# Sums of squares of the tokens: ScalarE on token-major copies in place of TensorE products, and eight matmuls on zeros instead of four

## The edit

Both token sets are also loaded token-major, 128 tokens on the partitions and 2048 features each: `memtok` (new input, 2 MB in two transfers) right after the first 7 weight tiles, and `xtok` (2 MB in two transfers; it is loaded a second time later, as before) after weight tile 11, over the first. ScalarE squares each half in place and adds up along the row, at units 9, 11, 20 and 21. The products on TensorE, their waits and the diagonals on VectorE are gone. A one-column matmul at unit 21 copies sums of the core's own 64 tokens to the upper 64 partitions. The small load `wg2` is issued after tile 18 instead of tile 14, since its place is now in use until then. The number of matmuls on zeros ahead of unit 0 goes from 4 to 8.

```diff
-WARM_UP = 4
+WARM_UP = 8
...
+        tok_place = na_place[:]
+        tok = (squares[:], following(tok_place, "tok_1", [P, D]))
...
 # sync
             for n in range(4, RAW_SLOTS):
                 load(n)
+            for t in range(NT):
+                sp.dma_start(tok[t], memtok[t]).then_inc(m_tok[t], 16)
             for n in range(RAW_SLOTS, TILES):
                 if n < RAW_SLOTS + 4:
                     i = n - RAW_SLOTS
                     sp.wait_ge(mT_lo, 2 * i + 2)
-                    sp.wait_ge(m_gram, i + 1)
                     sp.dma_start(stage[:, 1024 * i:1024 * (i + 1)], xT[i]).then_inc(xT_landed[i], 16)
                 load(n)
-                if n == 14:
+                if n == RAW_SLOTS + 4:
+                    for t in range(NT):
+                        sp.wait_ge(m_summed, t + 1)
+                        sp.dma_start(tok[t], xtok[t]).then_inc(x_tok_early[t], 16)
+                if n == 18:
+                    sp.wait_ge(x_summed, 1)
                     sp.dma_start(wg2, wg2s.rearrange("p (d c) -> p d c", d=2)).then_inc(wg2_landed, 16)
...
 # scalar
                 if u in SPLIT:
                     split(u)
+                if u in (9, 11, 20, 21):
+                    n, t = (0, (u - 9) // 2) if u < 20 else (1, u - 20)
+                    act.wait_ge((m_tok, x_tok_early)[n][t], 16)
+                    act.activation(tok[t], tok[t], ACT.Square, accum_out=(ssq_m, ssq_x)[n][:, t:t + 1]
+                                   ).then_inc((m_summed, x_summed)[n], 1)
...
 # vector
-                if u == 11:
-                    dve.wait_ge(m_gram, 4)
-                    dve.wait_ge(const_landed, 16)
-                    gram_diagonal(4, ssq_m).then_inc(m_ssq_ready, 1)
...
                 if u == 22:
-                    dve.wait_ge(x_gram, 4)
-                    link(dve.tensor_tensor(diag_own, ps[TQ:P, 6, T:T + TQ], fold[TQ:P], ALU.mult))
-                    dve.tensor_reduce(ssq_x[TQ:P, NT:NT + 1], diag_own, AX, ALU.add)
-                    link(gram_diagonal(6, ssq_x))
+                    dve.wait_ge(x_ssq_moved, 1)
+                    dve.tensor_copy(ssq_x[TQ:P, NT:NT + 1], ps[TQ:P, 6, 0:1])
                     dve.tensor_copy(ssq_x[0:TQ, NT:NT + 1], ssq_x[0:TQ, 0:1]).then_inc(x_ssq_ready, 1)
...
 # tensor
             for u in range(U_END):
-                if u < 8:
-                    (wait for the landed quarter of memT)
-                    for k in (2 * u, 2 * u + 1):
-                        mm = gram(k, 4)
-                    if u % 2:
-                        mm.then_inc(m_gram, 1)
-                if u in (13, 15, 17, 19):
-                    i = (u - 13) // 2
-                    pe.wait_ge(xT_landed[i], 16)
-                    for k in range(4 * i, 4 * i + 4):
-                        gram(k, 6)
-                        own_tok = stage_T[:, k, 0:TQ]
-                        mm = pe.matmul(ps[TQ:P, 6, T:T + TQ], own_tok, own_tok, start=False, stop=k == KT - 1,
-                                       skip_group_check=True)
-                    mm.then_inc(x_gram, 1)
...
+                if u == 21:
+                    pe.wait_ge(x_summed, 1)
+                    pe.wait_ge(const_landed, 16)
+                    pe.matmul(ps[TQ:P, 6, 0:1], fold2[0:TQ, TQ:P], ssq_x[0:TQ, 0:1], start=True, stop=True
+                              ).then_inc(x_ssq_moved, 1)
```

More of the change, by code:

```diff
@@ L135, with build_layer @@
 Y_AT = [(12, 1, 85), (0, 5, 98), (4, 5, 106), (8, 6, 111)]
-def build_layer(nc, wstream, xT, memT, xtok, vec, consts, maskb, gate_w, wg2s, bias_in, out):
+def build_layer(nc, wstream, xT, memT, memtok, xtok, vec, consts, maskb, gate_w, wg2s, bias_in, out):
     with ExitStack() as ctx:
@@ L216, in build_layer @@
         bias = sb("bias", [P, 4, T])[:]
-        diag = squares[:, 0:NT * P].rearrange("p (t c) -> p t c", t=NT)
-        diag_own = squares[TQ:P, NT * P:NT * P + TQ]
         gla_place = next_place()
@@ L264, in build_layer @@
         zeroed = sem("zeroed")
-        m_gram, m_ssq_ready, rstd_m_ready = sem("m_gram"), sem("m_ssq_ready"), sem("rstd_m_ready")
-        x_gram, x_ssq_ready, rstd_x_ready = sem("x_gram"), sem("x_ssq_ready"), sem("rstd_x_ready")
+        m_tok = [sem(f"m_tok{t}") for t in range(NT)]
+        x_tok_early = [sem(f"x_tok_early{t}") for t in range(NT)]
+        m_summed, rstd_m_ready = sem("m_summed"), sem("rstd_m_ready")
+        x_summed, x_ssq_moved, x_ssq_ready, rstd_x_ready = (sem(n) for n in
+                                                            "x_summed x_ssq_moved x_ssq_ready rstd_x_ready".split())
         mT_hi, mT_lo, xT_hi, xT_lo = sem("mT_hi"), sem("mT_lo"), sem("xT_hi"), sem("xT_lo")
@@ L377, in _ @@
                 pool.tensor_tensor(dst, dst, vcol[:, q:q + 1], ALU.mult).then_inc(gains_ready, 1)
-            pool.wait_ge(m_ssq_ready, 1)
+            pool.wait_ge(m_summed, 2)
             inv_rms(ssq_m, rstd_m, D, rstd_m_ready)
@@ L401, in _ @@
             pool.wait_ge(x_ssq_ready, 1)
+            pool.wait_ge(x_summed, 2)
             inv_rms(ssq_x, rstd_x, D, rstd_x_ready)
@@ L533, in _ @@
                         act.wait_ge(xT_lo, 8)
-                        act.wait_ge(x_gram, 4)
                     for d, b in enumerate((V_BGF, V_BGB)):
@@ L656, in stationary_lo @@
                                                 ALU.subtract)
-            def gram_diagonal(bank, ssq):
-                link(dve.tensor_tensor(diag, ps[:, bank:bank + NT, 0:P], ident.unsqueeze(1).to_broadcast([P, NT, P]), ALU.mult))
-                return dve.tensor_reduce(ssq[:, 0:NT], diag, AX, ALU.add)
             def times_up(f):
@@ L888, in up_T @@
                 fold_T(up_f, 5).then_inc(upT, 1)
[L890 to L895, removed]
             pe.wait_ge(zeroed, 1)
@@ L984, in _ @@
                 if u == 19:
-                    pe.wait_ge(m_ssq_ready, 1)
                     pe.wait_ge(k_scaled, 1)
                     key_T(4).then_inc(keyT, 1)
+                if u == 21:
[3 more added lines that the diff above has]
+                              ).then_inc(x_ssq_moved, 1)
                 if u == 24:
@@ L1212 @@
     wg2s = wg2s.reshape(4 * RANK, 2 * CH)
-    memT = by_columns(mem)
+    memT, memtok = by_columns(mem), np.ascontiguousarray(mem.reshape(NT, P, D))
     key = np.arange(T)
@@ L1225 @@
         in_maps.append({
-            "wstream": wstream, "xT": by_columns(xr), "memT": memT, "xtok": np.ascontiguousarray(xr.reshape(NT, P, D)),
+            "wstream": wstream, "xT": by_columns(xr), "memT": memT, "memtok": memtok, "xtok": np.ascontiguousarray(xr.reshape(NT, P, D)),
             "vec": vec, "consts": consts, "maskb": maskb, "gate_w": gate_w,
```

## The computation

```python
def rms_norm(x, g):
    y = x * rsqrt(mean(x * x, axis=-1) + 1e-6)
    return y * g

xn   = rms_norm(x, attn_norm)
proj = xn @ w_in                                  # (256, 2048) @ (2048, 5152)
kv   = rms_norm(mem, mem_norm) @ mem_wkv          # (256, 2048) @ (2048, 1024)
y    = concat(gated_linear_attention(proj), neighbourhood_attention(proj), memory_attention(proj, kv))
x    = x + y @ w_out
h    = rms_norm(x, ffn_norm)
gate, up = split(h @ ffn_w13)
x    = x + (silu(gate) * up) @ ffn_w2
```

## The kernel as it stood

| | |
|---|---|
| median of 3 runs | 615.74 us (614.41 to 616.57) |
| the profiled execution | 618.57 us |
| its span, slowest core | 616.6 us (cores: 612.8 to 616.6) |
| TensorE matmul busy | 518.7 us, 84% of the span |
| VectorE, ScalarE, GpSimd busy | 113.5, 124.8, 40.5 us |
| bytes moved by one core | 190.87 MB, mean 310 GB/s |
| the chain that ended last | DMA 51%, TensorE 48% |

### One profiled run, no edit

How to read it: one execution, slowest core, us unless ns; L and a number is a source line. 1 busy time by engine, 2 the same in 40 slices (tenths; PEclk the granted TensorE clock), 3 DMA queues, 4 the chain that set the end, 5 groups by cost and what they waited for, 6 DMA issues and landing times.

```text
span 616.1 us, 6114 instructions; the slowest of 8 cores (612.8 to 616.6 us)
## 1 busy us (share of the span) xinstructions
PE 518.5 (84%) x2504; PEld 256.9 (42%) x2504; DVE 113.5 (18%) x187; ACT 124.7 (20%) x211; POOL 39.4 (6%) x43
## 2 busy tenths in 40 slices
PE   5999999999999999999987677667766766666676
PEld 3888867575765666434332222222222222212222
DVE  3737432176352102102000000000000000000002
ACT  4636421384232333102100000000000000000010
POOL 1001211031141010100000000000000000000000
PEclk9999999999999999999989999999899999999998
DMA  7999827779999999999999999999999999999995
GB/s 206 316 335 332 238 79 227 274 253 292 327 328 270 332 340 341 340 339 312 344 344 339 341 335 339 329 331 340 342 333 340 324 334 340 340 338 344 334 327 172
DMA packets 27755, 190.87 MB, mean 310 GB/s; under 512 B 3216, under 2 KB 3344, under 8 KB 5328
## 3 DMA queue, kind: packets, MB, share of 16 engines
q1 hardware_dynamic: 27728, 190.48, 93.6%
HBM read 190.21 MB, written 0.26 MB: 309 GB/s over the span
## 4 chain that ended last, share of the span: by engine, by line
DMA 50%; PE 49%; DVE 0%; SPq 0%; ACT 0%; issue 0%
DMA raw<-wstream 23%; PE ps L855 19%; PE ps L862 14%; DMA w_late<-wstream 11%; DMA memory<-wstream 10%; DMA A_late<-wstream 5%; PE ps L894 3%; PE ps L942 3%; PE ps L1083 2%; PE ps L869 2%; PE ps L875 1%; PE ps L1015 1%; PE ps L918 1%; PE ps L993 1%; PE ps L1030 1%; PE ps L1051 1%
## 5 line engine op out<-in xcount | busy, mean ns | idle before, releaser
L862 PE MATMUL ps<-raw,x1T_s 128*64 128x512 f32 x296 | 74.2, 619 | 26.9 <-DMA raw<-wstream 26.7
L855 PE MATMUL ps<-w_hi,A_hi 128*128 128x512 f32 x160 | 65.7, 411 | 3.8 <-DVE w_lo L651 3.8
L855 PE MATMUL ps<-w_lo,A_hi 128*128 128x512 f32 x160 | 63.2, 395 | 0.0
L855 PE MATMUL ps<-w_hi,A_lo 128*128 128x512 f32 x160 | 63.1, 394 | 0.0
L664 DVE TENSOR_TENSOR hT_s<-ps,silu_g 128x256 f32<-128x256 f32 x11 | 4.7, 425 | 309.3 <-PE ps L869 309.3
L862 PE MATMUL ps<-w_late,x1T_s 128*64 128x512 f32 x192 | 46.8, 612 | 16.6 <-DMA w_late<-wstream 16.6
L651 DVE TENSOR_TENSOR w_lo<-raw,w_hi 128x1024 fp32r<-128x1024 f32 x38 | 49.7, 1319 | 41.8 <-ACT w_hi L447 41.7
L862 PEld LDWEIGHTS ps<-raw,x1T_s 128*64 128x64 f32 x296 | 18.0, 138 | 74.4 <-DMA raw<-wstream 53.8
L447 ACT ACTIVATE w_hi<-raw 128x1024 fp32r<-128x1024 f32 x38 | 39.6, 1057 | 29.3 <-PE ps L855 17.2
L862 PE MATMUL ps<-raw,own_x 128*64 128x512 f32 x160 | 39.5, 605 | 0.0
L855 PEld LDWEIGHTS ps<-w_hi,A_hi 128*128 128x128 f32 x160 | 30.5, 190 | 17.3 <-issue 5.9
(11 more groups left out here) (176 smaller groups left out, 503.0 us busy)
## 6 DMA issues: line engine op xcount, KB each, us to landing
raw<-wstream SPq DMA_DIRECT2D x93, 1024.0 KB, 24.0
w_late<-wstream SPq DMA_DIRECT2D x32, 1024.0 KB, 33.2
A_late<-wstream SPq DMA_DIRECT2D x16, 1024.0 KB, 33.7
k_e<-wstream SPq DMA_DIRECT2D x9, 1024.0 KB, 33.6
keys_gla<-wstream SPq DMA_DIRECT2D x8, 1024.0 KB, 33.5
memory<-wstream SPq DMA_DIRECT2D x8, 1024.0 KB, 33.7
stage<-wstream SPq DMA_DIRECT2D x7, 1024.0 KB, 32.9
stage<-xT SPq DMA_DIRECT2D x4, 512.0 KB, 18.4
```

Source lines behind the costliest of these rows:

```text
L855: mm = pe.matmul(ps[:, BANK[c] + t, :], tokens(2 * q + k, part, t), w[:, s, k, :], start=q == 0 and k == 0 and n == 0, stop=q == 7 and k = ...
L862: mm = pe.matmul(ps[k * TQ:(k + 1) * TQ, bank, :], stationary(k), raw[slot[u // 2]][:, 2 * (u % 2) + k, :], start=first, stop=last)
```

## A guess before measuring

TensorE was taken to pace the kernel until about 200 us, then the DMA queue. Relief of 21.7 us less two stalls left about 15 us, capped by the stream at 15 to 19; expected gain 13 us, 602.5 us, range 595 to 611.

## Timing with the edit

Faster: a run takes 1.7% less time than it did.

The changed kernel takes 604.94 us (median of 4 runs, 604.65 to 605.81) against 615.18 us for the kernel before in the same session (median of 4 runs, 614.41 to 616.57). The ratio is 0.9833, 95% interval 0.9811 to 0.9856: 10.3 us faster, between 8.9 and 11.6 us. The profiled execution took 605.81 us, the span of its slowest core is 603.7 us. Executions in which some cores showed a clearly lower granted clock than the others (one at 615.38 us with constant sums, three of the kernel before at 631 to 640 us) are left out of all medians and ratios here.

What follows compares the result with a forecast made beforehand.

Steps and rivals of the forecast that it cites:

- main mechanism: Until about 200 us TensorE paces the kernel by freeing weight-ring slots; from there the DMA queue is full to the end.
- the lead of TensorE: In the opening, after the relief and two stalls: TensorE about 15 us earlier, with 13 us expected at the end.
- The relief of TensorE: Work removed before memory units and later unit pairs, plus unit 0's closed gap: 6.2, 13.6 and 1.9 us, together 21.7 us.
- the clock of unit 0: Unit 0 takes 4.61 us against 2.75 after an idle gap; more matmuls on zeros should close it, 1.9 us.
- The waits of ScalarE for the copies: At units 9 and 20 ScalarE waits before splitting further weights: two TensorE stalls of about 3 us each.
- The cap of the stream: Between 60 and 200 us: 28 to 32 us unused, added bytes take 12.6 us, so at most 15 to 19 us gained.
- the slow side: Before unit 30, delayed split weights and small gate load make TensorE wait over 20 us; some 620 us; slower, chance 0.06.

## Afterwards

### Why the prediction held, and which of its terms were off

The prediction was 602.5 us, 13 us faster; measured are 604.94 us, 10.3 us faster. Its main mechanism was right: TensorE paces the opening, and the lead that it wins there is passed on to the weight stream, which runs full to the end. But the nearness of the number owes something to luck, because two errors partly cancel: the lead of TensorE was put at 15 us and was 9.55 us, and 2 us of it were expected to be lost on the way to the end, where none were.

Main cause of the measured gain: TensorE's matmuls for the sums of squares are gone, which, with the eight matmuls on zeros, is worth about 21 us in the opening, and what the token copies bring with them, above all the stalls and the lower clock behind ScalarE's waits for them, costs about half of it. With the sums set to a constant and no copies loaded the kernel was 20.6 us faster, with a lead of 20.67 us at the gate products (74.46 against 95.13 us). The changed kernel keeps 9.55 us of that lead (gate products at 85.58 us), and its end came 10.3 us earlier. Six kernels show the same relation, to within about 2 us. The lead is how much earlier a projection starts than in the kernel before, where it starts at 127.52 us:

| kernel | lead at the projection of 127.5 us | gain at the end |
|---|---|---|
| before, with eight matmuls on zeros | 0.67 us | -0.6 us (1.3 more or less) |
| squares moved later on ScalarE | 7.12 us | 6.8 us |
| copies loaded, no squares, constant sums | 7.59 us | 6.1 us |
| the change | 9.55 us | 10.3 us |
| squares later and wg2 loaded early | 17.61 us | 15.5 us |
| no copies, constant sums | 20.67 us | 20.6 us |

A seventh kernel, the change with only the gate load moved early, falls out of the table: it led by 3.19 us at that projection and ended 1.8% later than the kernel before, because TensorE ran at 0.81 of its clock from 56 to about 215 us, behind the projection too. So the lead there tells the gain only where TensorE keeps its clock afterwards.

Step by step:

- The relief of TensorE was put at 21.7 us (6.2 us before the memory units, 13.6 us before four later units, 1.9 us for the clock of unit 0). Right in size: 20.67 us with the copies out, and in the changed kernel itself the gate products, at 85.58 us, would start at 73.3 us without its stalls and slow stretches (12.3 us, next item), 21.8 us earlier than before. But the 1.9 us did not come from the zeros alone. With the eight matmuls on zeros alone on the kernel before, unit 0 ran in 2.76 us instead of 4.61 us but started 1.2 us later, because the zeros pushed the first products for the sums of squares back; the end did not move (ratio 1.001, 0.9989 to 1.0031).
- The waits of ScalarE for the copies were put at two stalls of TensorE of 3 us each. This is the term that was mis-sized. They measured 4.66 and 3.45 us, and each gap was followed by a stretch at the lower clock, which the sum did not have: after the first the 12 matmuls of one projection step took 4.32 us instead of 2.73 us, after the second 24 matmuls took 8.22 us instead of 5.66 us, 4.2 us together. 21.7 less 8.1 less 4.2 gives 9.4 us; the trace shows 9.55 us.
- The forecast said that TensorE would be about 15 us earlier. It was 9.55 us, for the two reasons just given.
- The cap of the stream was put at 15 to 19 us. The changed kernel did not come near it (DMA share 0.93 between 60 and 200 us). With both waits out of the way the share there was 1.00, and 17.6 us of lead became 15.5 us at the end, which is where the cap was put.
- TensorE was said to pace the kernel until about 200 us. The stream is full from there on, but TensorE has no gap either for another 90 us: the chain that ended last leaves TensorE for the stream only at 293.67 us in the kernel before and at 272.64 us in the changed one. This did not change the sum.
- A late load of the 256 KB gate weights was named only as a way to the slow side. It stands directly behind the measured gain: with the squares moved later the stalls of ScalarE went away, but TensorE then stood 6.2 us for that load, which lands at 97 us, ran at the lower clock again, and the gain was 6.8 us instead of 10.3 us. With the load moved early as well the gain was 15.5 us.

So of the 20.6 us the copies cost 10.3 us in the changed kernel. Moving both waits out brings 5.2 us of them back (10.3 to 15.5 us). The other 5.1 us remain with all bytes in the stream and the squares on ScalarE; the full stream speaks for the bytes, but the two were not parted. What the early gate load is worth with the squares left in place was not shown: that kernel ran at a granted clock of 0.81 for 160 us and took 1.8% longer than the kernel before.

### What to carry to other kernels

Moving work from a pacing engine to one that feeds it is worth the freed time only where the new work's inputs are there when its turn comes; in an engine that works in order, put the wait behind the work that the pacing engine needs next. Before changing one wait, look for the wait right behind it: here TensorE reached the gate load about 3 us after it had landed, and with only the first wait taken away it came before the load, stood 6.2 us for it, and the kernel got no faster. When a small transfer is moved because its place is in use, count the time that it spends behind the transfers already queued (17 to 27 us from issue to landing for 256 KB here) and not its own size.

### What the runs showed of the hardware

Gaps of TensorE cost more than their length. After gaps of 3.45, 4.66 and 6.66 us it came back at the lower clock (starts of the matmuls 0.43 us apart instead of 0.23 us, or a granted clock of 0.50), which cost 2.6, 1.6 and 5.1 us. In the kernel with both waits out no gap was longer than 2.1 us once the projections had begun, and the granted clock was 1.00 from 8 us on in every stretch read. Short gaps are not always free: in the kernel before, eight matmuls behind a gap of 2.27 us at 418 us took 3.29 us instead of 1.94 us, and the granted clock from 416 to 424 us was 0.79.

A third level appeared in one kernel: 0.81 of the full clock on all eight cores from 56 us to about 215 us in the profiled run; the mean clock over the whole kernel was 0.93 to 0.95 in each of its four runs. It began after the clock had come back from 0.50, with TensorE busy without a gap. The Trainium skill ("TensorE: Matmul & The Clock Gate", "Seeing it yourself") tells of a peak-current limiter that takes a whole die to 13/16 of the clock, 0.8125. The level in the trace agrees with that, though here it was seen on all cores of both dies; that it was this limiter is not shown by any run here. The kernel before and the one with both waits out, whose TensorE was as busy on all eight cores (139 to 140 of 140 us), held 1.00 in the same stretch.
